# A 16-byte pad between the k-tiles of ffT and between the slots of the split weights

**Profile.** One profiled execution on the slowest core, in us unless ns is written; L12 is line 12 of the kernel. 1 busy time (PEld: TensorE's weight loads), 2 busy tenths in 40 slices (PEclk: granted clock), 3 DMA queues, 4 the chain that ended last, 5 costly groups with the idle time before them and its releaser, 6 DMA issues.

```text
span 2151.4 us, 25561 instructions
## 1 busy us (share of the span) xinstructions
PE 2088.6 (97%) x9679; PEld 1723.7 (80%) x9679; DVE 1118.2 (52%) x1400; ACT 940.9 (44%) x1181; POOL 0.2 (0%) x4
## 2 busy tenths in 40 slices
PE   6999999999999999999999999799999999999997
PEld 5788888888888888878888987578888888888885
DVE  4545454454444445676567555544544544444444
ACT  6544444444434445454454244444444444434442
POOL 0000000000000000000000000000000000000000
PEclk9999999999999999999997699999999999999999
DMA  6566656666555555665540055256566656655553
GB/s 220 179 189 192 188 187 191 187 193 187 185 189 183 186 185 174 194 220 158 156 147 1 11 186 176 84 170 188 187 191 186 194 185 187 212 186 186 187 188 125
DMA packets 194343, 372.23 MB, mean 173 GB/s; under 512 B 12904, under 2 KB 15456, under 8 KB 194144
## 3 DMA queue, kind: packets, MB, share of 16 engines
q1 hardware_dynamic: 190176, 366.62, 54.1%
q10 hardware_dynamic: 4096, 4.64, 0.6%
HBM read 369.11 MB, written 2.10 MB: 173 GB/s over the span
## 4 chain that ended last, share of the span: by engine, by line
PE 94%; DVE 3%; ACT 2%; ACTq 1%; issue 1%; DVEq 0%
PE psum L1201 87%; PE psum L1212 2%; PE psum L1483 1%; PE psum L1437 1%; PE psum L1305 1%; PE psum L1405 0%; DVE xT_lo L779 0%; PE psum L1418 0%; ACT w_hi L421 0%; ACT xT_hi L444 0%; ACT silu_gate L451 0%; DVE w_lo L743 0%; DVE att L1088 0%; PE psum L1569 0%; DVE x L879 0%
## 5 line engine op out<-in xcount | busy, mean ns | idle before, releaser
L743 DVE TENSOR_TENSOR w_lo<-w_raw,w_hi 128x1024 fp32r<-128x1024 f32 x696 | 850.8, 1225 | 922.4 <-ACT w_hi L421 921.2
L421 ACT ACTIVATE w_hi<-w_raw 128x1024 fp32r<-128x1024 f32 x696 | 736.7, 1061 | 1043.0 <-PE psum L1201 1032.9
L1201 PE MATMUL psum<-w_hi,xT_hi 128*128 128x512 f32 (+1 forms) x1824 | 713.3, 391 | 7.3 <-DVE xT_lo L779 4.9
L1201 PE MATMUL psum<-w_hi,xT_lo 128*128 128x512 f32 (+1 forms) x1824 | 708.9, 389 | 0.0
L1201 PE MATMUL psum<-w_lo,xT_hi 128*128 128x512 f32 (+1 forms) x1824 | 708.4, 388 | 0.0
L1201 PEld LDWEIGHTS psum<-w_hi,xT_hi 128*128 128x128 f32 x1824 | 343.3, 188 | 79.6 <-DVE xT_lo L779 6.2
L1201 PEld LDWEIGHTS psum<-w_hi,xT_lo 128*128 128x128 f32 x1824 | 343.0, 188 | 70.6
L1201 PEld LDWEIGHTS psum<-w_lo,xT_hi 128*128 128x128 f32 x1824 | 343.3, 188 | 69.0
L1201 PE MATMUL psum<-w_hi,ffT_hi 128*128 128x512 f32 x928 | 369.0, 398 | 2.4 <-DVE ffT_lo L1168 2.4
L1201 PE MATMUL psum<-w_lo,ffT_hi 128*128 128x512 f32 x928 | 367.0, 396 | 0.0
L1201 PE MATMUL psum<-w_hi,ffT_lo 128*128 128x512 f32 x928 | 366.9, 395 | 0.0
(11 more groups left out here) (199 smaller groups left out, 705.3 us busy)
## 6 DMA issues: line engine op xcount, KB each, us to landing
w_raw<-in_g SPq DMA_DIRECT2D x176, 512.0 KB, 3.5
w_raw<-in_u SPq DMA_DIRECT2D x176, 512.0 KB, 3.5
w_raw<-in_d SPq DMA_DIRECT2D x176, 512.0 KB, 3.8
w_raw<-in_w_in SPq DMA_DIRECT2D x88, 512.0 KB, 3.6
w_raw<-in_w_out SPq DMA_DIRECT2D x32, 512.0 KB, 3.8
w_raw<-in_wk SPq DMA_DIRECT2D x8, 512.0 KB, 4.7
w_raw<-in_wv SPq DMA_DIRECT2D x8, 512.0 KB, 3.8
w_raw<-in_cw SPq DMA_DIRECT2D x8, 512.0 KB, 3.7
```

The costliest lines, as they stand in the source:

```text
L421: nc.scalar.activation(w_hi[:, slot], w_raw[:, slot], ACT.Copy).then_inc(w_hi_ready, 1)
L743: nc.vector.tensor_tensor(w_lo[:, slot], w_raw[:, slot], w_hi[:, slot].bitcast(F32), ALU.subtract)\
L1201: mm = nc.tensor.matmul(dst[:, t, 0:width], act_t, w[:, slot, kk, 0:width], start=(first and kk == 0 and n == 0), stop=(last and kk == KT_ ...
```

**Timings so far.**

| | before |
|---|---|
| time, median of 3 | 2153.41 us |
| span of the profiled execution | 2151.4 us (granted TensorE clock 0.981 on average) |
| TensorE matmul (PE) busy | 2088.6 us, 97% |
| TensorE weight load (PEld) busy | 1723.7 us, 80% |
| VectorE (DVE) busy | 1118.2 us, 52% |
| ScalarE (ACT) busy | 940.9 us, 44% |
| chain that ended last | PE 94%, of it line 1201 87% |
| DMA | 372.23 MB, mean 173 GB/s |

**Task.**

```python
x = x + 0.5 * swiglu(rmsnorm(x, ffn1_norm), w_gate, w_up, w_down)   # 2048 -> 5632 -> 2048
h = rmsnorm(x, mix_norm) @ w_in                                     # 2048 -> 5936
x = x + concat(hgrn2_mix(h...), nsa_mix(h...)) @ w_out              # 2048 -> 2048
x = x + mem_cross_attn(rmsnorm(x, xattn_norm), rmsnorm(mem, mem_norm), wq, wk, wv, wo)
x = x + 0.5 * swiglu(rmsnorm(x, ffn2_norm), w_gate2, w_up2, w_down2)
return rmsnorm(x, final_norm)

def swiglu(h, w_gate, w_up, w_down):
    return (jax.nn.silu(h @ w_gate) * (h @ w_up)) @ w_down
```

**Patch.**

`PAD` is 4 elements of 4 bytes. Each k-tile of ffT_hi and ffT_lo stands 1040 bytes after the one before instead of 1024, and each slot of w_hi and w_lo 4112 bytes instead of 4096. Within a slot the two k-tiles still stand 2048 bytes apart. xT and w_raw keep their addresses. Tiles placed over ffT at offset 16384 or more move up by 704 bytes, which is what the pads of 44 k-tiles add to ffT_hi. The instructions and their number are the same.

```diff
+PAD = 4
...
         w_raw = put("w_raw", [P, SLOTS, KT_U, NW], F32)
-        w_hi = put("w_hi", [P, SLOTS, KT_U, NW], F32R)
-        w_lo = put("w_lo", [P, SLOTS, KT_U, NW], F32R)
+        w_hi, w_lo = (put(n, [P, SLOTS, KT_U * NW + PAD], F32R)[:, :, 0:KT_U * NW].rearrange("p s (k n) -> p s k n", k=KT_U)
+                      for n in ("w_hi", "w_lo"))
...
         ff = at[0]
-        ffT_hi = put("ffT_hi", [P, KF, SEQ], F32R)
-        ffT_lo = put("ffT_lo", [P, KF, SEQ], F32R)
+        ffT_hi, ffT_lo = (put(n, [P, KF, SEQ + PAD], F32R)[:, :, 0:SEQ] for n in ("ffT_hi", "ffT_lo"))
...
             for s in shape[1:]:
                 n *= s
+            if off >= 16384:
+                off += KF * 4 * PAD
             assert ff + off + n <= ff_end, name
```

**After the run.** Run time went up by 1.1%.

The kernel takes 2177.23 us (median of 4 runs, 2176.40 to 2177.51) against 2153.20 us before: a ratio of 1.0107 with a 95% interval of 1.0095 to 1.0119, 24 us slower. The span of the profiled execution is 2174.5 us, 23.1 us longer.

What follows compares the result with a forecast made beforehand. The prediction took TensorE to bound the kernel, busy for 97% of the span. Its terms, 20.8 us more for xT passes and 6.7 us less for ffT passes, summed to +14 us: 2168 us, range 2145 to 2192 us.

Steps and rivals of the forecast that it cites:

- what bounds, and that a slower pitch adds up: Whole kernel: TensorE busy for 97% of the span, DVE and ACT wait for it, so pitch changes add up to +14 us.
- the xT passes: 5,472 passes with xT stationary: moved weight slots raise them from 227.1 to about 230.9 ns, 20.8 us more.
- the ffT passes: 2,784 passes with ffT stationary: walking starts bring them from 233.3 to about 230.9 ns, 6.7 us less.
- a start on a multiple of 64 is the cheap case: Operands of TensorE's passes: pitch depends on addresses, multiples of 64 bytes are cheap, walking starts land in between; 6.2 ns apart.
- that aligned slots would be spared: Weight slots: w_hi and w_lo leave the multiple of 64 in three slots of four; the dear case charges only those.
- The dear case: Moving operand w_hi, w_lo: pays the full 6.2 ns on three quarters of all passes, 38 us more.
- The strongest counter-case: Moving operand's start costs nothing, only ffT passes change, about 2147 us; faster by over 0.2% was given chance 0.31.

**Why the prediction was right on the time and wrong on a reason.**

The forecast was 2168 us, 14 us more than before, with a range of 2145 to 2192; measured were 2177.23 us, 24 us more.

**The main cause.** Spacing the four slots of w_hi and w_lo 16 bytes further apart moved the moving operand off the places at which, with xT standing where it does, TensorE starts a pass every 226.7 ns. With the slot pad alone, and ffT unpadded, the kernel took 2178.20 us against 2154.00 before; with the ffT pad alone it took 2151.23. Both together took 2177.23. TensorE bounds nearly the whole span, so the 5,472 passes with xT paid nearly in full: the first gate and up stage went from 226.8 to 231.5 ns a pass and from 487.8 to 497.6 us. Whether this cost comes from the changed distance to xT or from leaving the multiples of 64 bytes is not separated: with the weights a constant 16 bytes off and xT left, the xT passes took 231.7 ns, and with all operands 16 bytes off together 231.7 to 232.2.

**Right: what bounds, and that a slower pitch adds up.** The prediction took the time from the start of one pass to the next, not the length of its record, and said that DVE and ACT would not matter. VectorE's splits took 1.23 us before and after, and TensorE went on without new waits. It counted 8,256 passes with moved operands and left out the 48 passes of the mixing stage whose stationary operand has 66 columns, which read the same weight slots; from the first to the last of them it took 10.85 us before and 10.87 after.

**Right in sign, too small in size: the xT passes.** They were to go from 227.1 to about 230.9 ns, for 20.8 us. In the gate and up stages they went up by 4.7 ns; 5,472 passes at that are 25.7 us, and the kernel with the slot pad alone lost 24.2 us. That 230.9 came so near the 231.5 of the first gate and up stage was in part luck. It was the mean of the 48 passes with 66 columns, whose stationary k-tiles walk by 264 bytes, and stood for starts that walk; but with the weights a constant 16 bytes off, and nothing walking, the xT passes took 231.7 ns as well.

**Right in sign, too large in size: the ffT passes.** They were to gain 2.4 ns each, 6.7 us in all. They gained 1.3 ns in the down stages (233.3 to 232.0), 2,784 x 1.3 ns = 3.6 us. Without the slot pad the ffT passes gained 1.5 ns (231.8) and the kernel 2.8 us. How much of that is the walk, and how much that ffT also starts 128 bytes later, is not separated. Both terms were off in the direction that makes the kernel slower, by 4.9 and 3.1 us, and that is 8 of the 9 us by which the measured time is above the 2168 us of the forecast.

**Wrong: "a start on a multiple of 64 is the cheap case".** The prediction read the difference between the xT and the ffT passes as each operand's own distance from a multiple of 64 bytes. With the slots spaced by 64 extra bytes, and every operand on a multiple of 64, the kernel still took 2173.09 us: passes settled at 226.7 ns in the slot that stood at distance 0 from the stationary operand (modulo 512 bytes for w_hi, modulo 256 for w_lo), but at 233.3 in the one that stood 192 bytes further. With the weights moved by 64 bytes and xT left, xT passes took 228.9 ns and the kernel 2165.26 us. With everything moved by 64 bytes and ffT brought to the same place as xT, all passes took 226.7 ns and the kernel 2136.14. What the runs show in its place has two parts. Between operands that are on multiples of 64, the distance from the stationary to the moving one counts, and a common shift by 64 bytes does not. Off a multiple of 64, keeping the distance does not help: with all operands 16 bytes off, passes took 230.3 to 233.3 ns and the kernel 2174.23 us.

**Wrong: that aligned slots would be spared.** The dear case of the prediction, 38 us more, charged only the three slots of four that leave the multiple of 64. After the change the passes in slot 0, where w_hi stands as before and w_lo is on a multiple of 64, take as long as the others: in the first gate and up stage 231.5 ns, against 230.6, 231.7 and 232.1 in the other slots and 227.1 before. With w_lo alone moved by 16 bytes, one pass in three, the kernel took 2181.15 us, no less than the 2180.33 with w_hi and w_lo both moved. Passes with both operands in place are slower, too, when displaced ones run between them. With the slots 64 bytes further apart, it took five passes in slot 0 to come down to 226.7 ns.

**The strongest counter-case**, that the moving operand's place costs nothing and the kernel ends at about 2147 us, fell with the slot pad alone. Its sign for ffT was right: the kernel with the ffT pad alone came out at 2151.23.

In SBUF — State Buffer, section "Who interferes with whom", the Trainium skill gives TensorE two read ports, one for the matmul's moving operand and one for weight loads, and calls them independent. The weight loads' records agree with that, at 187 to 189 ns on average in all of these kernels, but the pitch is not independent of how the two operands stand: with only the stationary ffT moved by 32 bytes it fell from 233.3 to 226.7 ns. The measurement decides: in this stream of loads and matmuls the placement has a price, though no run shows that the two reads themselves collide. The same page's section "Operand start alignment" asks that a float32 operand start on a multiple of 4 bytes, and says that this is a rule of legality; all the places tried here meet it, and w_lo alone 16 bytes off was worth 27 us.

What stays open is the mechanism. That the two reads meet in the same part of SBUF is a guess that no run shows, and the layouts off a multiple of 64 are not explained by distance. For ffT as it stood before, 32 bytes off a multiple of 64 and 32 bytes from the weights' place, no run tells the two apart.

**What to carry to other kernels.**

Where TensorE streams matmul after matmul, compare the pitch from start to start between stages of the same shape and clock. If it differs, try the stationary and the moving tiles at the same place modulo 512 bytes, on a multiple of 64, by moving one base address: here 32 bytes ahead of one tile took 2154.44 to 2140.63 us. Places 0 and 64 were tried. Pads and odd-sized small tiles placed ahead of a large one change this place unseen, and w_lo alone displaced, the moving operand of one pass in three, cost as much as w_hi and w_lo together.

**What the runs showed of the hardware.**

- The pitch of float32r passes, 128x128 stationary and 128x512 moving at full clock, settled at 226.7 ns with w_hi at distance 0 from the stationary operand and w_lo at 0 or 256, modulo 512; at a mean of 228.9 with both at 64, cycling between 225 and 232; at 233.3 with w_hi at 192 and w_lo at 448, and with both at 32, as ffT and the weights stood before. With w_hi at 128 and w_lo at 384 the mean was 232.9, not settled within a unit.
- The addresses alone don't set the pitch. With all operands 16 bytes off a multiple of 64, the two down stages ran the same instructions on the same addresses at 230.3 and at 233.3 ns.
- The pitch is repeatable all the same: in the first gate and up stage of the kernel after, each of the 48 passes of four slots has its own pitch, between 225 and 240 ns, and it comes back within 1 ns from one round of the slots to the next, except in the round with the transposes and in some passes of the rounds beside it.
- The length of a matmul's record moved by 4 ns (391 to 395) where the pitch moved by 4.7: the record hints at it, but only the starts give the size.
